# A decoder trunk with a mixture of experts: tokens of an expert fetched as rows from HBM instead of gathered by one-hot products

### What does this kernel compute?

```python
h = rms_norm(x, norm_ffn_g[1])                     # (256, 1024)
logits = h @ router                                # (256, 8)
top_vals, top_idx = lax.top_k(logits, 2)
gates = jax.nn.softmax(top_vals, axis=-1)
combine = sum(one_hot(top_idx, 8) * gates[..., None], axis=1)
y = 0
for e in range(8):
    g, u = split(h @ w_gate_up[e], 2)              # w_gate_up[e]: (1024, 5632)
    y = y + combine[:, e:e+1] * ((silu(g) * u) @ w_down[e])   # w_down[e]: (2816, 1024)
x = x + y
out = rms_norm(x, final_norm_g)
```

### What does the change do?

The normalised tokens are no longer split into hi and lo and gathered by PE. GpSimd writes them to a tensor in HBM (`xn_rows`). The table behind the one-hot products for the slots' gates gets one more column, the token's number, so that the product `slot_sums` gives for each slot its gates and its token. VectorE writes the token numbers as integers, and GpSimd fetches the 128 rows of 4 KB with an indirect transfer into `xe`; PE turns them with 8 transposes, behind two down parts of stage 2 (`FETCHED`), where the gather products were behind the eleventh wide part. ScalarE and VectorE round the turned rows in the same place of the order, two parts later. Ahead of the first expert, four splits of weight parts on VectorE move to behind the routing, and the fillers' numbers change.

```diff
...
+token_no = small[:, 60:60 + TC]
...
+xe = sbuf_in(beside)("xe", [P, D])
...
-beside.close()
-xn_hi = sbuf_in(beside)("xn_hi", [P, TC, D], F32R)
-xn_lo = sbuf_in(beside)("xn_lo", [P, TC, D], F32R)
...
-pick_r = sbuf_in(late_stack)("pick_r", [P, TC, P], F32R)
...
-        pool.wait_ge(xn_hi_ready, c + 1)
-        pool.tensor_tensor(xn_lo[:, c, :], xn[:, c, :], xn_hi[:, c, :].bitcast(F32), ALU.subtract
-                           ).then_inc(xn_split, 1)
+        pool.wait_ge(xn_ready, 2 * TC + c + 1)
+        pool.dma_start(xn_rows[c * P:(c + 1) * P, :], xn[:, c, :]).then_inc(xn_out, 16)
+    pool.wait_ge(xn_out, 16 * TC)
+    def rows_of_slots(n, g):
+        pool.wait_ge(token_ready, g + (E * n + 1))
+        pool.indirect_dma_start(xe[:, :], None, xn_rows[:, :],
+                                bass.IndirectOffsetOnAxis(ap=slot_token[:, 0:1], axis=0)).then_inc(xe_in, 16)
+    def rows_of_pass(n):
+        for g in range(E):
+            rows_of_slots(n, g)
+    rows_of_pass(0)
+    pool.wait_ge(routed, 1)
+    n_pass = pool.value_load(passes_i[0:1, 0:1], min_val=1, max_val=2)
+    with pool.If(n_pass > 1):
+        rows_of_pass(1)
...
-    act_e.wait_ge(logitsT_ps, 1)
-    for c in range(TC):
-        activation(xn_hi[:, c, :], xn[:, c, :], ACT.Copy).then_inc(xn_hi_ready, 1)
...
         act_e.wait_ge(part_used, at.parts(STAGE))
+        act_e.wait_ge(slot_gate_sb, at.count(1, E * at.n + 1))
         activation(ye_hi[:, :], bank(4, 2), ACT.Copy, scale=slot_gate[:, :]).then_inc(ye_hi_ready, 1)
...
                 silu(two)
-            if q == WIDE - 1 and not last:
-                act_e.wait_ge(part_used, two.parts(WIDE))
+            if q == WIDE + FETCHED - 1 and not last:
                 gathered(it + (E * n + 2))
...
     normalise(0)
-    for p in range(4, 6):
-        split_lo(dve, Before, 2 * FIRST_WO + p + PART_SLOTS)
     dve.wait_ge(part_used, 2 * FIRST_MOE)
...
     lo_hT()
-    split_block_end(2 * FIRST_MOE)
...
     dve.memset(gates[:, :, 2 * E:2 * E + 1], 0.0)
+    dve.tensor_copy(gates[:, :, 2 * E + 1], token_no)
     dve.tensor_copy(gates[:, :, 0:E], comb)
...
-    step(dve.tensor_reduce(passes[:, 0:1], bank(7)[:, TC * E:(TC + 1) * E], AX.X, ALU.max))
-    step(ts(passes[:, 1:2], passes[:, 0:1], float(P), 1.0, ALU.is_gt, add))
-    dve.tensor_copy(passes_i[:, :], passes[:, 1:2]).then_inc(routed, 1)
...
-            ts(pick_r[:, c, :], slot_no[:, :], key[:, c, bass.ds(i, 1)], None, ALU.is_equal).then_inc(pick_ready, 1)
+    def tokens_of_slots(n, g, b=7):
+        dve.wait_ge(slot_ps, g + (E * n + 1))
+        dve.tensor_copy(slot_token[:, :], bank(b)[:, 2 * E + 1:2 * E + 2]).then_inc(token_ready, 1)
+        dve.tensor_copy(slot_gates[:, :], bank(b)[:, 0:2 * E + 1]).then_inc(slot_sb, 1)
...
             if q == 4:
-                dve.wait_ge(pickT_ps, it + (E * n + 1))
-                step_in_loop(dve.tensor_copy(slot_gates[:, :], bank(7)[:, 0:2 * E + 1]), n, it)
+                dve.wait_ge(slot_sb, it + (E * n + 1))
                 dve.tensor_copy(slot_gate[:, :], slot_gates[:, bass.ds(it + E * n, 1)]).then_inc(slot_gate_sb, 1)
                 if not last:
+                    dve.wait_ge(pickT_ps, it + (E * n + 1))
                     pick_tokens(it + (E * n + 1))
+            if q == 7 and not last:
+                tokens_of_slots(n, it + 1)
             if q == WIDE - 1:
                 hidden_of(two)
-                if not last:
-                    gathered(it + (E * n + 2))
+            if q == WIDE + FETCHED - 1 and not last:
+                gathered(it + (E * n + 2))
...
-    def step_in_loop(ins, n, it):
-        ins.then_inc(slot_gate_sb, 1)
-        dve.wait_ge(slot_gate_sb, 2 * it + (2 * E * n + 1))
...
-        pick_tokens(E * n)
...
-        else:
-            dve.wait_ge(xn_split, TC)
+        pick_tokens(E * n)
+        if n == 0:
+            step(dve.tensor_reduce(passes[:, 0:1], bank(7)[:, TC * E:(TC + 1) * E], AX.X, ALU.max))
+            step(ts(passes[:, 1:2], passes[:, 0:1], float(P), 1.0, ALU.is_gt, add))
+            dve.tensor_copy(passes_i[:, :], passes[:, 1:2]).then_inc(routed, 1)
+        tokens_of_slots(n, 0, 6)
+        dve.wait_ge(xn_out, 16 * TC)
...
+        if n == 0:
+            for q in range(2, PART_SLOTS):
+                split_lo(dve, first, q)
...
-        pe.wait_ge(pick_ready, 4 * n)
+        pe.wait_ge(xe_in, 16 * n)
...
-            for c in range(TC):
-                for k, z in enumerate((xn_hi, xn_lo)):
-                    ins = mm(bank(6, 2)[:, dc * P:(dc + 1) * P], z[:, c, dc * P:(dc + 1) * P], pick_r[:, c, :],
-                             start=(c == 0 and k == 0), stop=(c == TC - 1 and k == 1))
+            ins = transpose(bank(6, 2)[:, dc * P:(dc + 1) * P], xe[:, dc * P:(dc + 1) * P])
...
+    def slot_sums(n, b=7):
+        pe.wait_ge(pick_ready, TC * n)
+        for c in range(TC):
+            ins = mm(bank(b)[:, 0:2 * E + 2], pick[:, c, :], gates[:, c, :], start=(c == 0), stop=(c == TC - 1))
+        ins.then_inc(slot_ps, 1)
...
-    def down(at):
+    def down(at, m0=0, m1=DC):
         b = (at.s - 1) % 3
-        before = at.count(3, 3 * E * at.n + at.s)
-        pe.wait_ge(turned_hi_ready, before)
-        pe.wait_ge(turned_lo_ready, before)
-        for m in range(DOWNS[b]):
+        if m0 == 0:
+            before = at.count(3, 3 * E * at.n + at.s)
+            pe.wait_ge(turned_hi_ready, before)
+            pe.wait_ge(turned_lo_ready, before)
+        for m in range(m0, min(m1, DOWNS[b])):
             part = part_ready(at, at.first_down + m)
...
-            transpose(bank(6)[:, c * P:(c + 1) * P], pick[:, c, :])
-        for c in range(TC):
-            ins = mm(bank(7)[:, 0:2 * E + 1], pick[:, c, :], gates[:, c, :], start=(c == 0), stop=(c == TC - 1))
+            ins = transpose(bank(6)[:, c * P:(c + 1) * P], pick[:, c, :])
...
-        wide(two, 4, 11)
+        wide(two, 4, 6)
+        if not last:
+            slot_sums(it + (E * n + 2))
+        wide(two, 6, WIDE)
+        down(two, 0, FETCHED)
...
+            pe.wait_ge(slot_sb, it + (E * n + 2))
...
-        wide(two, 11, WIDE)
-        down(two)
+        down(two, FETCHED)
...
-            pe.wait_ge(slot_gate_sb, 2 * it + (2 * E * n + 2))
...
-        keep_running(48, 2)
-        pe.wait_ge(xn_split, TC)
+        keep_running(20, 2)
+        slot_sums(E * n + 1, 6)
+        keep_running(40, 2)
+        pe.wait_ge(slot_sb, E * n + 1)
...
-        keep_running(22, 2)
+        keep_running(18, 2)
...
```

More of the change, by code:

```diff
@@ L94 @@
 SCATTERS = 2 * (E + 1)
+FETCHED = 2
 assert STAGE % PART_SLOTS == 0 and STAGE == 2 * RAW_SLOTS and 2 * FIRST_MOE % PART_SLOTS == 0
@@ L295, in trunk @@
         key = sm("key", [P, TC, 2 * E + 1])
-        gates = sm("gates", [P, TC, 2 * E + 1])
+        gates = sm("gates", [P, TC, 2 * E + 2])
         passes = sm("passes", [P, 8])
@@ L300, in trunk @@
         slot_gate = sm("slot_gate", [P, 1])
+        slot_token = sm("slot_token", [P, 1], U32)
         moe_stack.close()
@@ L311, in trunk @@
         rel_scratch = nc.dram_tensor("rel_scratch", [P, H * RELW], F32, kind="Internal")
+        xn_rows = nc.dram_tensor("xn_rows", [SEQ, D], F32, kind="Internal")
         x32_in, xres_in = sem("x32_in"), sem("xres_in")
@@ L356, in trunk @@
             sem("cnt_ps"), sem("routed"))
-        xn_hi_ready, xn_split = sem("xn_hi_ready"), sem("xn_split")
+        xn_out, xe_in, token_ready = sem("xn_out"), sem("xe_in"), sem("token_ready")
         pick_ready, gather_ps, xeT_hi_ready, xeT_lo_ready = (
             sem("pick_ready"), sem("gather_ps"), sem("xeT_hi_ready"), sem("xeT_lo_ready"))
-        pickT_ps, pickT_sb, slot_gate_sb = sem("pickT_ps"), sem("pickT_sb"), sem("slot_gate_sb")
+        pickT_ps, pickT_sb, slot_ps, slot_sb, slot_gate_sb = (
+            sem("pickT_ps"), sem("pickT_sb"), sem("slot_ps"), sem("slot_sb"), sem("slot_gate_sb"))
         gate_silu, hidden_ready, turned_ps, turned_hi_ready, turned_lo_ready = (
@@ L699, in _ @@
             pool.iota(slot_no[:, :], [[1, P]], base=0, channel_multiplier=0,
-                      allow_small_or_imprecise_dtypes=True).then_inc(pool_const, 3)
+                      allow_small_or_imprecise_dtypes=True).then_inc(pool_const, 2)
+            pool.iota(token_no, [[P, TC]], base=0, channel_multiplier=1,
+                      allow_small_or_imprecise_dtypes=True).then_inc(pool_const, 1)
             pool.wait_ge(pool_const, CONSTS)
```

### Where does the old version spend its time?

One profiled execution on the slowest core, in us unless ns is written; L12 is line 12 of the kernel. 1 busy time (PEld: TensorE's weight loads), 2 busy tenths in 40 slices (PEclk: granted clock), 3 DMA queues, 4 the chain that ended last, 5 costly groups with the idle time before them and its releaser, 6 DMA issues.

```text
span 1310.6 us, 20428 instructions
## 1 busy us (share of the span) xinstructions
PE 1257.3 (96%) x7025; PEld 1082.8 (83%) x7025; DVE 1024.8 (78%) x1272; ACT 872.0 (67%) x1077; POOL 71.5 (5%) x75
## 2 busy tenths in 40 slices
PE   3899999999999899999999999999999999999995
PEld 2788888888898788898898898898898898898894
DVE  7965555555567775988988988988988989989994
ACT  8625544444556635777877877877877877877883
POOL 4725000000000010000000000000000000000000
PEclk8899999999999998999999999999999999999997
DMA  7069955553370224999999999999999999999950
GB/s 130 34 158 353 344 184 185 191 193 129 128 258 33 82 97 173 395 382 352 321 376 354 318 379 352 321 381 348 325 382 343 328 381 335 331 380 336 335 195 34
DMA packets 132523, 349.00 MB, mean 266 GB/s; under 512 B 22384, under 2 KB 63536, under 8 KB 121008
## 3 DMA queue, kind: packets, MB, share of 16 engines
q1 hardware_dynamic: 132464, 348.24, 74.8%
HBM read 343.22 MB, written 2.62 MB: 264 GB/s over the span
## 4 chain that ended last, share of the span: by engine, by line
PE 88%; DVE 6%; ACT 4%; issue 1%; SPq 0%; DMA 0%; DVEq 0%; ACTq 0%
PE ps L1949 26%; PE ps L1951 26%; PE ps L1950 26%; PE ps L1766 4%; PE ps L2222 2%; DVE lo L474 1%; PE ps L1859 1%; PE ps L2263 1%; PE ps L2264 1%; DVE xn L1385 1%; PE ps L1895 1%; PE ps L1824 1%; ACT hi L468 1%; ACT xn L768 1%; PE ps L1838 0%
## 5 line engine op out<-in xcount | busy, mean ns | idle before, releaser
L474 DVE TENSOR_TENSOR lo<-raw,hi 128x1024 fp32r<-128x1024 f32 (+1 forms) x668 | 754.1, 1170 | 188.9 <-ACT hi L468 172.8
L468 ACT ACTIVATE hi<-raw 128x1024 fp32r<-128x1024 f32 (+1 forms) x674 | 674.2, 1019 | 291.2 <-PE ps L1951 290.3
L1949 PE MATMUL ps<-hi,xeT_hi 128*128 128x512 f32 (+1 forms) x768 | 288.0, 375 | 0.0
L1951 PE MATMUL ps<-hi,xeT_lo 128*128 128x512 f32 (+1 forms) x768 | 285.1, 371 | 0.0
L1950 PE MATMUL ps<-lo,xeT_hi 128*128 128x512 f32 (+1 forms) x768 | 284.9, 371 | 0.0
L1951 PEld LDWEIGHTS ps<-hi,xeT_lo 128*128 128x128 f32 x768 | 144.1, 188 | 20.3
L1949 PEld LDWEIGHTS ps<-hi,xeT_hi 128*128 128x128 f32 x768 | 144.5, 188 | 19.5
L1950 PEld LDWEIGHTS ps<-lo,xeT_hi 128*128 128x128 f32 x768 | 144.3, 188 | 19.6
L1949 PE MATMUL ps<-hi,turned_hi 128*128 128x512 f32 x352 | 137.6, 391 | 2.7 <-issue 2.7
L1951 PE MATMUL ps<-hi,turned_lo 128*128 128x512 f32 x352 | 137.9, 392 | 0.0
L1950 PE MATMUL ps<-lo,turned_hi 128*128 128x512 f32 x352 | 137.8, 391 | 0.0
(11 more groups left out here) (318 smaller groups left out, 1355.9 us busy)
## 6 DMA issues: line engine op xcount, KB each, us to landing
raw<-in_moe_w_gate_up_dram SPq DMA_DIRECT2D x256, 512.0 KB, 6.1
raw<-in_moe_w_down_dram SPq DMA_DIRECT2D x88, 1024.0 KB, 6.7
raw<-in_moe_w_gate_up_dram SPq DMA_DIRECT2D x128, 384.0 KB, 4.1
raw<-in_ffn_w_gate_up_dram SPq DMA_DIRECT2D x44, 512.0 KB, 6.0
raw<-in_attn_w_qkv_dram SPq DMA_DIRECT2D x24, 512.0 KB, 4.6
raw<-in_ffn_w_down_dram SPq DMA_DIRECT2D x22, 512.0 KB, 4.4
raw<-in_ssm_w_glu_dram SPq DMA_DIRECT2D x16, 512.0 KB, 6.6
raw<-in_attn_w_o_dram SPq DMA_DIRECT2D x8, 512.0 KB, 10.0
```

The source lines that it names most:

```text
L468: nc.scalar.activation(hi[at.slot(p)][:, 0:at.width(p)], raw[r][:, cols], ACT.Copy).then_inc(hi_ready, 1)
L474: dve.tensor_tensor(lo[at.slot(p)][:, 0:at.width(p)], raw[r][:, cols], hi[at.slot(p)][:, 0:at.width(p)].bitcast(F32), ALU.subtract).then_i ...
L1949: mm(o, left[0], right[0], start=first, stop=False)
L1951: return mm(o, left[1], right[0], start=False, stop=last)
```

### What were the times without the change?

| what | value |
| --- | --- |
| median of 3 runs | 1311.15 us (1311.03 to 1312.06) |
| profiled execution | 1312.35 us, its span 1310.6 us |
| busy PE / DVE (VectorE) / ACT (ScalarE) / POOL (GpSimd) | 96% / 78% / 67% / 5% |
| chain that ended last, PE's share | 88% |
| first gather on PE, at 491.35 us | 5.19 us, 32 matmuls |
| filler on PE behind it, at 496.55 us | 4.27 us, 22 transposes |
| first product of the experts starts | 500.82 us |
| weight transfer of 512 KB for the experts, issue to landing | median 6.1 us |
| the splitting of normalised tokens on GpSimd (xn_lo) | 2.37 us each, two of them |

### What was expected?

The prediction took PE to bound the expert part. From 1311.2 us it took 18.0 us for seven gathers and 5 us ahead of the first expert, giving 1288 us; it said 1289 us, range 1282 to 1302.

### What happened to the run time?

The edit saved 1.6% of the run time.

The kernel takes 1290.42 us (median of 4 runs, 1289.49 to 1291.15) against 1311.09 us for the kernel before (median of 4, 1310.06 to 1312.06): a ratio of 0.984, 95% interval 0.9826 to 0.9855, or 20.7 us less. The profiled execution took 1290.11 us, its span is 1288.3 us, 22.3 us under the span before.

A forecast was written before the change was run, and what follows sets the result against it.

The forecast's parts named there:

- PE bounds the experts: Expert part: PE is busy all the time at full clock, so time leaving its stream there leaves the kernel.
- same: Whole kernel: the outcome of no change in time, chance 0.04, beside faster 0.88 and slower 0.08.
- 18.0 us from seven gathers: Seven experts after the first: 8 transposes (0.95 us) replace 32 products (3.52 us), saving 2.57 us each, 18.0 us.
- the four products for the slots' sums were there already and only move: Seven experts: the four sum products were taken as moved only, with no cost counted.
- 5 us ahead of the first expert: Stretch ahead of the first expert: net gain of 5 us, between 1 and 7.
- The main term: Ahead of the first expert: without GpSimd's subtraction, two tiny VectorE operations (2.38 and 2.28 us) give 4.4 us back.
- the rest of the 5 us: Ahead of the first expert: gather and filler give way to sums, copy, fetch, fillers, transposes and rounding; no separate net size.
- 5.19 us for this gather: Ahead of the first expert: the time taken for the first gather, which the change replaces.
- The fetch is hidden: Behind an expert: indices leave VectorE near 12 us ahead of the transposes, against 6 us to landing; no stall expected.
- The strongest way to slower: Seven experts: fetch takes 16 us, PE stands 4 us each, 28 us against 23 gained, about 1316 us; slower 0.08.
- The weights keep up: Experts: the fetch's added 0.5 MB and the faster PE raise the transfer demand, with no stall expected.
- The 372 GB/s forecast: Experts: transfer demand rises to about 372 GB/s, under the 402 GB/s of 560 to 580 us.

### Why the prediction held, and where its steps were off

**The main cause: PE did fewer products.** I predicted 1289 us (1282 to 1302), and the kernel took 1290.42 us. Most of the gain, 16.1 of 22.3 us between the two profiled spans, lies in the seven experts whose gather ran in the loop, and it is PE's own time: 32 one-hot products of 3.52 us became 8 transposes of 0.87 us. With 24 idle transposes put back on PE in each expert, and the fetch kept, the kernel took 1308.83 us, 18.4 us more. With 24 of the 32 products left out of the kernel before, and nothing fetched, it took 1290.99 us against 1312.03 us (its result lacks what those products gathered). The fetch as such brings no time; it is what allows the products to go without losing the result. The gain is 1.6%. If a gain counts only from 2% on, this one is "same", to which I gave 0.04, although my own number was only 1.7% below.

**PE bounds the experts: right.** PE stays busy for 99.95 of 100 us between 700 and 800 us, and with the 24 transposes put back an expert was 2.63 us longer, 0.11 us for each. The 0.2 us that PE now waits in each expert for a one-hot matrix (next paragraph) is too short to show in that share.

**18.0 us from seven gathers: too much, 16.1 us.** The gather itself shrank by 2.65 us, slightly more than the 2.57 I had, but an expert's period fell only from 98.93 to 96.63 us, by 2.30 us. The step that failed is "the four products for the slots' sums were there already and only move". With most of the gather's products left out and the sums in their old place, an expert took 96.28 us, the full 2.65 us less, so what else the change does there costs 0.35 us an expert, 2.5 us in all. PE's starts show 0.33 of the 0.35. The two transposes of the one-hot matrix and the four sums stood together and added 0.59 us to PE's stream; apart they add 0.14 and 0.69 us. In the 0.69 lies a wait of 0.2 us: the first sum starts 0.40 us behind the product ahead of it, because VectorE has only just written the one-hot matrix. The other 0.09 us comes behind such a group: its first product is 0.26 us ahead of the next one instead of 0.17 us, once before and now twice. That an earlier one-hot matrix would give the 0.2 us back was not tried.

**5 us ahead of the first expert: near in size, 4.2 us, but partly by luck.** The main term was right. Two small VectorE operations of 2.38 and 2.28 us became 0.17 us each, 4.3 us. With two subtractions of 128x1024 put back on GpSimd at that place, the kernel took 1294.05 us, 3.6 us more, two small VectorE operations took 2.34 and 2.29 us, and the first product started 4.3 us later. The Trainium skill, in "SBUF — State Buffer", section "SBUF: two separate sides", says that GpSimd and VectorE share a port pair as an exclusive lock: a GpSimd instruction on one side, and on the other a VectorE operation in a mode that uses two ports, or one with two inputs in SBUF while GpSimd's reads SBUF; the one that starts first has the pair for its whole instruction and the other is blocked. The trace agrees: each of the two small operations lasts as long as one whole subtraction, 2.38 and 2.28 us beside subtractions of 2.37 us.

Replacing the gather by the fetch was forecast to bring the rest of the 5 us here. It brought nothing: from the start of PE's first gather to the first product it was 9.2 us, and from the start of the sums that replace it to the first product it is 9.5 us. That it came out so even is luck, for the 9.2 us hold a fall of the clock that the prediction did not see in its 5.19 us for this gather. At the full clock the gather takes 3.52 us, as in the loop, and the rounding behind it 2.5 us; from these rows I estimate 6.0 us instead of 9.2, so the fetch path is about 3.5 us longer than a gather at full clock. The fall stands in both traces with this gather ahead of the first expert (0.50 from 493.4 us, and 0.51 from 493.9 us in the kernel with products left out of the loop alone) and not in the changed kernel, whose clock was 1.00 from 485.0 to 495.7 us. With the two subtractions put back PE stood for 3.4 us ahead of the sums, and the clock fell there as well, for 3.4 us. What brings it down is not shown; ahead of the gather PE had stood for 1.23 us.

PE's fillers, too, hold this path now. VectorE's last one-hot matrix is ready at 485.41 us, and the sums start at 486.19 us, when the 20 fillers ahead of them are through. Fewer of them might give 0.8 us; no run tries it.

**A term I did not have: 0.7 us.** The kernel before split two weight parts (2.27 us on VectorE, on the chain) between the residual additions of the two token chunks; the change takes these splits out. VectorE's second addition starts 1.2 us earlier, PE's transposes of its result only 0.6 us, as 40 fillers hold PE until 473.54 us, and the turning of the logits 0.7 us. The four splits in their new place, 4.56 us beside the fetch, are done 0.5 us ahead of the operation that VectorE does next, so they cost nothing.

**The fetch is hidden: right, with less to spare than I said.** I gave it 12 us and a need of 6. It had 10.2 us from the start of the operation that writes the indices (566.30 us) to the first transpose's own start (576.48 us). It is issued 0.4 us later and lands a median of 7.4 us after its issue (7.2 to 7.8), so 1.9 to 2.6 us are left in the seven experts. The step sized wrongly is the landing: 6 us, from a weight transfer of the same size, against 7.4 us. Ahead of the first expert, with idle DMA engines, it landed in 4.4 us, for which I had estimated 4. The strongest way to slower, PE standing 4 us in each of seven experts, did not come. What it would look like was seen with the transposes put back behind the eleventh wide part: PE waited 38.9 us in seven for the rows, came out of the wait near half clock (0.53), and the kernel took 1342.01 us (one run). My price for such a wait, 28 us for 7 x 4, left that clock out: there it added 13 us to 39.

**The weights keep up: right.** The pace rose to 365 GB/s, 415 in the 20 us with a fetch, and PE did not wait for a weight part. The 372 GB/s forecast does not come out of its own terms: 34.6 MB and the fetched 0.5 MB in 96.4 us are 364 GB/s.

**1.3 us in the tail, a term I did not have.** 0.4 us of it is the change's own: the sums now stand one expert ahead, so the last expert has none, and from its first turning of hidden values to its turning of the last block it takes 28.8 us instead of 29.2 us (29.2 us too with the gather's products left out, where the sums stay). The other 0.9 us is not: the last scatter and what follows do the same work. The granted clock was 1.00 in that scatter (1276.3 to 1278.6 us) and 0.72 in that of before (1297.7 to 1300.5 us), and VectorE's last addition, which waits for it, ended 3.5 us instead of 4.0 us after its start. The remaining 0.4 us I have not traced. The kernel with the gather's products left out shows that such stretches fall differently from kernel to kernel: its last down parts ran at 1.00 where the kernel before had 0.69, and were 1.5 us shorter. The median of before is also 1.3 us under its profiled execution, so 20.7 us of medians and 22.3 us of spans are the same gain.

### What carries over to other kernels?

Where PE is full, count what each of its small products takes from start to start (here 0.11 us) and ask which only move data; a transfer can do that for nothing, provided the indices are known early enough; where nothing hides it, as ahead of the first expert here, it was no faster than the products. Ask for the lead from the landing time beside the traffic of that stage (7.4 us here, 4.4 us idle), and remember that a wait of 6 us on PE costs more than itself, because PE comes out of it at the lower clock. On a serial path of tiny operations look for one that takes as long as another engine's large one: two of them were worth 4.3 us here. And look at the granted clock before you take a duration as the price of some work: the same 32 products took 5.00 us in one place and 3.52 us in another.

### What did the runs show of the hardware?

- VectorE operations of 16 elements per partition took 2.3 to 2.4 us when a GpSimd subtraction of two SBUF operands (2.4 us) ran, in two kernels, with different operations held (a sum of two operands and a copy; a copy and an addition of a constant).
- An indirect transfer of 128 rows of 4 KB holds GpSimd for 0.93 us, although VectorE is busy for 92% of the time there, and lands 7.2 to 7.8 us after its issue beside weight transfers (415 GB/s with the fetch itself, from 560 to 580 us), 4.4 us with idle DMA engines.
- PE waiting for 6.0 us came back at a clock of 0.53 over the next 4 us. The Trainium skill, "TensorE: Matmul & The Clock Gate", section "Part 1: The HAM clock gate (the "warmup" mystery)", says that the throttled clock is the default and that activity releases it. This trace agrees: eight transposes took 1.97 us behind the wait and 0.87 us where PE had not waited, and the clock was 1.00 again from 578 to 582 us.
- The first product behind a group of transposes or sums stood 0.26 us ahead of the next one, where products among themselves stand 0.17 us apart (384 columns).
